# Finishing the rotary step one chunk later, and one exponential over two PSUM banks

## The chip, the cores and the metric

The kernel runs on the eight cores of one Trainium2 chip. The metric is device time in microseconds (us) of the slowest core. Each core has a tensor engine (PE, with a separate row PEld for loading weights), a vector engine (DVE), a scalar engine (ACT), a DMA-issuing engine for weights (POOL) and one for the other transfers (SP).

## The reference

One decoder layer, batch 4, 2048 tokens, width 4096:

- mod = SiLU(c) W_ada + b_ada, cut into six vectors of 4096
- h = RMSNorm(x) (1 + scale1) + shift1, then one projection of h to q, k, v (2048 columns each) and to three conv inputs (2048 each)
- rotary embedding on the two 64-wide halves of every q and k head (16 heads of 128): t1 cos - t2 sin, t2 cos + t1 sin
- differential attention: (softmax(q1 k1) - lambda softmax(q2 k2)) v under a causal mask, normed per head
- a gated depthwise conv of width 3, an output projection, a SwiGLU feed-forward part of width 11008, and a final RMSNorm

## The kernel before, in words

Two cores share a sequence; a core owns 1024 tokens and also computes k and v of the other 1024. The stages follow each other with barriers between them: modulation, norm and projection of the other half (k, v only), norm and projection of the own half (q, k, v, conv), attention, output projection, feed-forward. Every engine executes its own list in program order. A small class (`Sched`) writes these lists and puts semaphore waits before an instruction; all instructions are issued by one line, L135, so the profile names that line for all of them and the tiles tell them apart. Buffers are taken from rings: `get` hands out a slot and the token that frees it.

**Weights** come through a ring of three slots (`wload`, L309), fetched and cast by POOL. A tile of w_in is 4096 rows by 256 columns, so it holds two heads. POOL may load a slot again when the PE instruction that was last when the slot was released has ended (`wring.release(wi, S.last("pe"))`, L559).

**The rotary step** (`rope_chunk`, L513) runs for every head and for each of two groups of 512 tokens: 32 chunks of k for the other half, then 32 of q and 32 of k for the own half, 96 in all. One chunk is 32 accumulating matmuls (128x512) into one of four PSUM banks; ACT copies the sum to a bf16 tile T (a ring of two); PE multiplies T by a permutation (`permb`, held in `constb`) into one of two further banks; DVE forms T cos, the permuted tile times sin, and their sum; SP stores the result. PE's list has the permutation directly after the chunk's own 32 matmuls, ahead of the next chunk's. After the heads the v columns follow: 128x256 matmuls from the same weight ring.

**Attention** runs over tasks. For each head and each block of 128 queries (128 such blocks in all) there are two tasks of four key blocks from the other half, then the own key blocks up to the diagonal in tasks of up to four: 28 tasks a head, 448 in all. `phase_A` (L751) does a task's scores on PE, 256 columns for each key block (both halves of the differential pair), in two PSUM banks of a ring of two pairs; then ACT takes exp of the first bank into `p1t` and, if the task has more than two key blocks, exp of the second bank into `p2t`. For keys of the other half the exponential has a bias that is read from `flags_s`; otherwise it is 0. Both exponentials wait for the last score matmul. `phase_B` (L782) multiplies the exponentials with v, eight matmuls of 129 columns for four key blocks; the first four wait for the first exponential, the others for the second. The order is: scores of task t, exp of task t, then the v matmuls of task t-1. At the end of a query block a short chain runs on DVE and ACT (reciprocal, two scalings, Square, Ln, Exp, scaling; "the block's end" below), and a transpose on PE, which is put two tasks later (`flush_T`, L827). Every 18 tasks one group of the modulation (`ada_group`, L375) is put in: two weight tiles of w_ada and 32 matmuls of 512 columns.

Of the kernel before, what the change touches and what calls it, by code (L numbers as in the profile page):

```python
# [12 lines left out]
AF = mybir.ActivationFunctionType  # L13
ALU = mybir.AluOpType
# [162 lines left out]
def build(cfg):  # L177
# [32 lines left out]
    out = nc.dram_tensor("out", [TOWN, D], F32, kind="ExternalOutput").ap()  # L210
# [9 lines left out]
    S = Sched()  # L220
# [81 lines left out]
    permb = btake(128)  # L302
# [24 lines left out]
    try:  # L327
# [158 lines left out]
        def in_proj(half):  # L486
# [26 lines left out]
            def rope_chunk(wt, wtok, cc, head, is_q):  # L513
                for (t0, n) in groups:
                    bi, bank, bfree = pr.get()
                    ps = psum[:, bank, 0:n]
                    last = None
                    for k in range(KC):
                        last = S.op("pe", lambda e, ps=ps, k=k, t0=t0, n=n: e.matmul(ps, lhsT=wt[:, k, cc * 128:(cc + 1) * 128],
                                                                                     rhs=hT[:, k, t0:t0 + n], start=(k == 0), stop=(k == KC - 1)),  # L520
                                    deps=[wtok, bfree, t_h] if k == 0 else (), signal=(k == KC - 1))
                    ti, tslot, tfree = tring.get()
                    T = Tb[:, tslot, 0:n]
                    t1 = S.op("act", lambda e, T=T, ps=ps: e.activation(out=T, in_=ps, func=AF.Copy), deps=[last, tfree])
                    pr.release(bi, t1)
                    b2i, bank2, b2free = pr2.get()
                    ps2 = psum[:, bank2, 0:n]
                    t2 = S.op("pe", lambda e, ps2=ps2, T=T: e.matmul(ps2, lhsT=permb, rhs=T, start=True, stop=True), deps=[t1, b2free, t_c])
                    tm = tmpf[:, tslot, 0:n]
                    t3 = S.op("dve", lambda e, tm=tm, T=T, t0=t0, n=n: e.tensor_tensor(out=tm, in0=T, in1=cos_s[:, t0:t0 + n], op=ALU.mult),  # L530
                              deps=[t1, t_tab, tfree])
                    qi, qslot, qfree = qring.get()
                    qo = qst[:, qslot, 0:n]
                    t4 = S.op("dve", lambda e, qo=qo, ps2=ps2, t0=t0, n=n: e.tensor_tensor(out=qo, in0=ps2, in1=sin_s[:, t0:t0 + n], op=ALU.mult),
                              deps=[t2, qfree])
                    pr2.release(b2i, t4)
                    t5 = S.op("dve", lambda e, qo=qo, tm=tm: e.tensor_tensor(out=qo, in0=qo, in1=tm, op=ALU.add), deps=[t4, t3])
                    tring.release(ti, (t2, t5))
                    if is_q:
                        d1 = S.dma("sp", lambda e, qo=qo, t0=t0, n=n: e.dma_start(out=q1_scr[head, :, t0:t0 + n], in_=qo[0:64, :]),  # L540
                                   sem_q[qi], deps=[t5])
                        d2 = S.dma("sp", lambda e, qo=qo, t0=t0, n=n: e.dma_start(out=q2_scr[head, :, t0:t0 + n], in_=qo[64:128, :]),
                                   sem_q[qi], deps=[t5])
                        qring.release(qi, d2)
                        store_toks.append(d2)
                    else:
                        d1 = S.dma("sp", lambda e, qo=qo, t0=t0, n=n: e.dma_start(out=k_scr[head, :, tok0 + t0:tok0 + t0 + n], in_=qo),
                                   sem_q[qi], deps=[t5])
                        qring.release(qi, d1)
                        store_toks.append(d1)  # L550

            for (off, is_q) in ((QOFF, True), (KOFF, False)):
                if is_q and half == 0:
                    continue
                for c0 in range(0, QKW, WNC):
                    wt, wtok, wi = wload(wsrc(w_in, 0, KC, off + c0, WNC), KC, WNC)
                    for cc in range(WNC // 128):
                        rope_chunk(wt, wtok, cc, (c0 // 128) + cc, is_q)
                    wring.release(wi, S.last("pe"))  # L559
            for c0 in range(0, AW, WNC):  # L560
                wt, wtok, wi = wload(wsrc(w_in, 0, KC, VOFF + c0, WNC), KC, WNC)
                for tb in range(NB):
                    bi, bank, bfree = pr.get()
                    ps = psum[:, bank, 0:WNC]
                    last = None
                    for k in range(KC):
                        last = S.op("pe", lambda e, ps=ps, k=k, tb=tb: e.matmul(ps, lhsT=hT[:, k, tb * 128:(tb + 1) * 128], rhs=wt[:, k, :],
                                                                                start=(k == 0), stop=(k == KC - 1)),
                                    deps=[wtok, bfree, t_h] if k == 0 else (), signal=(k == KC - 1))
                    vi, vslot, vfree = vring.get()  # L570
                    vo = vst[:, vslot, :]
                    eng = "act" if tb % 2 == 0 else "dve"
                    if eng == "act":
                        t1 = S.op("act", lambda e, vo=vo, ps=ps: e.activation(out=vo, in_=ps, func=AF.Copy), deps=[last, vfree])
                    else:
                        t1 = S.op("dve", lambda e, vo=vo, ps=ps: e.tensor_copy(out=vo, in_=ps), deps=[last, vfree])
                    pr.release(bi, t1)
                    r0 = tok0 + tb * 128
                    d1 = S.dma("sp", lambda e, vo=vo, r0=r0, c0=c0: e.dma_start(out=v_scr[r0:r0 + 128, c0:c0 + WNC], in_=vo), sem_v[vi], deps=[t1])
                    vring.release(vi, d1)  # L580
                    store_toks.append(d1)
                wring.release(wi, S.last("pe"))
# [120 lines left out]
        kh = car.bf([2, TALL])  # L703
        vraw = car.bf([2, TALL // 128, 128])
        vh = car.bf([2, TALL // 128, 129])
        p1t = car.bf([2, 512])
        p2t = car.bf([2, 512])
        o1n = car.f32([2, 128])
        osb = car.f32([2, 128])
        onb = car.bf([2, 128])  # L710
# [40 lines left out]
        def phase_A(tk):  # L751
            h, i, grp = tk["h"], tk["i"], tk["grp"]
            if h not in head_state:
                head_prologue(h)
            hs, tv = head_state[h]["hs"], head_state[h]["tv"]
            ng = len(grp)
            si, sp_, sfree = sring.get()
            banks = (2 * sp_, 2 * sp_ + 1)
            lastS = None
            for gi, (kb, oth, diag) in enumerate(grp):  # L760
                ps = psum[:, banks[gi // 2], (gi % 2) * 256:(gi % 2) * 256 + 256]
                lastS = S.op("pe", lambda e: e.matmul(ps, lhsT=kh[:, hs, kb * 128:(kb + 1) * 128], rhs=qq[:, hs, :, i * 128:(i + 1) * 128],
                                                      start=True, stop=not diag),
                             deps=[tv, sfree, t_init], signal=not diag)
                if diag:
                    lastS = S.op("pe", lambda e: e.matmul(ps, lhsT=identb, rhs=trimask2, start=False, stop=True), deps=[t_c])
            pi, pslot, pfree = pring.get()
            bias = flags_s[:, 0:1] if grp[0][1] else 0.0
            n1 = min(ng, 2) * 256
            n2 = max(ng - 2, 0) * 256  # L770
            pa = p1t[:, pslot, 0:n1]
            e1 = S.op("act", lambda e: e.activation(out=pa, in_=psum[:, banks[0], 0:n1], func=AF.Exp, scale=0.125, bias=bias),
                      deps=[lastS, pfree, t_c])
            e2 = e1
            if n2:
                pb = p2t[:, pslot, 0:n2]
                e2 = S.op("act", lambda e: e.activation(out=pb, in_=psum[:, banks[1], 0:n2], func=AF.Exp, scale=0.125, bias=bias),
                          deps=[lastS, pfree])
            sring.release(si, e2)
            tk.update(pi=pi, pslot=pslot, e1=e1, e2=e2)  # L780

        def phase_B(tk):  # L782
# [7 lines left out]
            pslot = tk["pslot"]  # L790
            lastPV = None
            for gi, (kb, oth, diag) in enumerate(grp):
                pt, ee = (p1t, tk["e1"]) if gi < 2 else (p2t, tk["e2"])
                for a in (0, 1):
                    st_ = tk["first"] and gi == 0 and a == 0
                    fin = tk["last"] and gi == len(grp) - 1
                    c0_ = (gi % 2) * 256 + a * 128
                    lastPV = S.op("pe", lambda e: e.matmul(O[:, a, :], lhsT=pt[:, pslot, c0_:c0_ + 128], rhs=vh[:, hs, kb, :],
                                                           start=st_, stop=fin, skip_group_check=True),
                                  deps=[ee, qs["ofree"], tv], signal=(gi == len(grp) - 1 and a == 1))  # L800
# [352 lines left out]
```

How the kernel before makes its waits and increments, by code:

```python
        def run(engobj, name):  # L128
            for (w, fn, inc, amt, srcl) in self.ops[name]:
                for key, val in w:
                    engobj.wait_ge(sems[key], val)
                if fn is None:
                    continue
                name_, a_, k_ = fn
                ins = getattr(engobj, name_)(*a_, **k_)
                LINEMAP[ins.ins.name] = srcl
                if inc is not None:
                    ins.then_inc(sems[inc], amt)
```

## Time and profile before

| what | value |
|---|---|
| time, median of 3 runs | 9251.76 us |
| the three runs | 9380.03, 9251.76, 8822.16 us |
| the profiled execution's own time | 8390.78 us |
| its span (core 7, the slowest of 8) | 8389.2 us |
| spans of the eight cores | 8260.6 to 8389.2 us |
| PE busy, ACT busy, DVE busy | 6982.3, 1063.6, 1771.1 us |
| DMA: moved, mean | 1080.45 MB, 129 GB/s |

The profile is of one execution. The busy time of PE is not PE at its peak, since matmuls overlap and their ends are modelled. "Idle before" is the time in which an engine stood still just before the instructions of a group, and the name behind the arrow is what ended that.

### The profile page before, as it was taken

The page shows a single profiled execution, that of the slowest core. Times are in us where ns is not written, and L with a number is a line of the kernel's source. Part 1 is how long each engine was busy: PE and PEld are TensorE (multiplying, and loading weights), DVE is VectorE, ACT ScalarE, POOL GpSimd, SP SyncE. Part 2 cuts the span into 40 slices and gives each one's busy share as a digit, 9 for nine tenths or more (in the row PEclk, how much of TensorE's full clock was granted, in tenths as well). Part 3 has the DMA queues.
Part 4 walks back from the last instruction along what each step waited for, and adds up shares of the span by engine and source line. Part 5 has one row for each costly group of instructions (what it writes and reads, how often), then busy time and mean ns, then how long its engine had stood idle before and what let it go on. Part 6 is the DMA issues. An engine that isn't in the chain of part 4 may idle for free.

```text
span 8389.2 us, 94578 instructions; the slowest of 8 cores (8260.6 to 8389.2 us)
## 1 busy us (share of the span) xinstructions
PE 6982.3 (83%) x39328; PEld 3734.3 (45%) x39328; DVE 1771.1 (21%) x3338; ACT 1063.6 (13%) x2215; POOL 685.6 (8%) x492
## 2 busy tenths in 40 slices
PE   2337967899788847777996999999995999999998
PEld 0123663358344335555883444444442444444443
DVE  0023123220111112222221222111224111222223
ACT  0022021000000036665002000000002000000001
POOL 0000000000000000000000111111110111111110
PEclk7669989999899979999998999999997999999999
DMA  9994774556777789999997999999998999999999
GB/s 126 136 151 78 87 126 74 82 83 94 91 92 95 98 116 141 139 139 135 150 137 124 141 147 144 146 144 146 151 149 174 134 145 143 149 149 142 145 147 160
DMA packets 1586707, 1080.45 MB, mean 129 GB/s; under 512 B 154992, under 2 KB 1572848, under 8 KB 1581552
## 3 DMA queue, kind: packets, MB, share of 16 engines
q0 software_dynamic: 1461888, 910.20, 88.7%
q1 hardware_dynamic: 124400, 164.20, 6.6%
q8 instruction: 319, 5.23, 0.2%
q14 instruction: 100, 0.82, 0.0%
HBM read 1925.75 MB, written 58.75 MB: 237 GB/s over the span
## 4 chain that ended last, share of the span: by engine, by line
PE 71%; DMA 17%; ACT 5%; issue 3%; DVE 3%; another core or an unknown queue 1%; SPq 0%; ACTq 0%; DVEq 0%; POOLq 0%
PE psum L135 71%; DMA wpool<-w_ada 5%; ACT arena L135 4%; DMA wpool<-w_gate 4%; DMA wpool<-w_down 3%; DMA wpool<-w_in 2%; DVE arena L135 2%; DMA arena<-xin 1%; DMA wpool<-w_up 1%; DVE consts L135 1%; ACT consts L135 1%; DMA arena<-x_scr 0%; DMA mod_scr<-consts 0%; SPq L135 0%
## 5 line engine op out<-in xcount | busy, mean ns | idle before, releaser
L135 PE MATMUL psum<-arena,wpool 128*128 128x512 bf16 (+1 forms) x18176 | 3792.8, 370 | 209.4 <-DMA wpool<-w_in 144.7
L135 PE MATMUL psum<-wpool,arena 128*128 128x256 bf16 (+1 forms) x15232 | 2520.5, 329 | 419.5 <-DMA wpool<-w_ada 315.5
L135 PEld LDWEIGHTS psum<-arena,wpool 128*128 128x128 bf16 x18176 | 1711.0, 98 | 2261.9 <-issue 285.1
L135 PEld LDWEIGHTS psum<-wpool,arena 128*128 128x128 bf16 x15232 | 1506.7, 99 | 1420.7 <-issue 564.3
L135 DVE TENSOR_TENSOR arena<-psum,arena 128x512 f32<-128x512 f32 (+3 forms) x988 | 640.5, 648 | 3755.8 <-PE psum L135 3738.8
L135 ACT ACTIVATE arena<-psum 128x512 bf16<-128x512 f32 (+3 forms) x700 | 368.5, 549 | 5483.9 <-PE psum L135 5201.7
L135 PE MATMUL psum<-arena 128*128 128x129 bf16 (+1 forms) x4800 | 509.7, 253 | 294.3 <-ACT arena L135 200.6
L135 DVE TENSOR_TENSOR arena<-arena 128x512 f32<-128x512 f32 (+2 forms) x832 | 542.0, 651 | 841.3 <-ACT arena L135 592.0
L135 PEld LDWEIGHTS psum<-arena 128*128 128x128 bf16 x4800 | 365.9, 104 | 431.2 <-issue 396.2
L135 ACT ACTIVATE arena<-psum,consts 128x512 bf16<-128x512 f32 (+1 forms) x896 | 463.2, 588 | 272.1 <-PE psum L135 269.0
L135 PE MATMUL psum<-consts,arena 128*128 128x128 f32 x768 | 140.4, 362 | 348.6 <-DVE arena L135 345.9
L135 ACT ACTIVATE arena<-arena 128x128 f32<-128x128 f32 (+1 forms) x160 | 156.0, 975 | 1330.6 <-DMA arena<-x_scr 560.5
L135 PEld LDWEIGHTS psum<-consts,arena 128*128 128x128 f32 x768 | 131.2, 196 | 358.4 <-issue 357.9
L135 POOL DMA_DIRECT2D wpool<-w_ada x96 | 111.3, 1160 | 1951.4 <-PE psum L135 1940.4
L135 POOL DMA_DIRECT2D wpool<-w_up x92 | 154.2, 1676 | 1384.0 <-PE psum L135 1384.0
L135 POOL DMA_DIRECT2D wpool<-w_in x64 | 107.2, 1675 | 1703.4 <-PE psum L135 1703.4
L135 POOL DMA_DIRECT2D wpool<-w_gate x92 | 154.1, 1675 | 1044.9 <-PE psum L135 1044.9
L135 POOL DMA_DIRECT2D wpool<-w_down x128 | 131.8, 1030 | 1148.4 <-PE psum L135 1148.4
L135 DVE TENSOR_SCALAR arena<-psum,consts 128x128 bf16<-128x128 f32 (+1 forms) x512 | 171.8, 390 | 63.4 <-PE psum L135 63.1
L135 DVE TENSOR_TENSOR arena<-psum,consts 128x512 f32<-128x512 f32 x48 | 33.2, 692 | 677.9 <-PE psum L135 677.9
L135 DVE SCALAR_TENSOR_TENSOR arena<-arena,consts 128x128 bf16<-128x128 f32 (+2 forms) x168 | 122.0, 726 | 177.3 <-ACT consts L135 164.4
L135 PE MATMUL psum<-arena,constb 128*128 128x512 bf16 x96 | 36.1, 376 | 96.5 <-ACT arena L135 96.5
(28 smaller groups left out, 531.6 us busy)
## 6 DMA issues: line engine op xcount, KB each, us to landing
wpool<-w_ada POOLq DMA_DIRECT2D x96, 2048.0 KB, 35.1
wpool<-w_gate POOLq DMA_DIRECT2D x80, 2048.0 KB, 23.2
wpool<-w_up POOLq DMA_DIRECT2D x80, 2048.0 KB, 23.7
wpool<-w_down POOLq DMA_DIRECT2D x96, 1408.0 KB, 17.6
wpool<-w_in POOLq DMA_DIRECT2D x64, 2048.0 KB, 26.2
wpool<-w_down POOLq DMA_DIRECT2D x32, 1280.0 KB, 12.0
arena<-xin SPq DMA_DIRECT2D x16, 2048.0 KB, 8.5
wpool<-w_out POOLq DMA_DIRECT2D x16, 2048.0 KB, 27.6
```

What stands on the lines that cost most here:

```text
L135: ins = getattr(engobj, name_)(*a_, **k_)
```

## The change

In `in_proj`, what a rotary chunk does after ACT's copy (the permutation on PE, the three DVE operations, the stores) becomes a function `rope_finish`, which is called one chunk later: after the next chunk's 32 matmuls and its copy have been put into the lists. The last chunk is finished before the v columns.

In attention the two exponentials of a task become one over up to 1024 columns, which lie in two neighbouring PSUM banks, and `p1t` and `p2t` become one tile `ptl`. All v matmuls of a task wait for that one exponential.

```diff
                     t1 = S.op("act", lambda e: e.activation(out=T, in_=ps, func=AF.Copy), deps=[last, tfree])
                     pr.release(bi, t1)
-                    b2i, bank2, b2free = pr2.get()
...
+                    if pending_rope:
+                        pending_rope.pop(0)()
+                    pending_rope.append(lambda T=T, t1=t1, ti=ti, tslot=tslot, tfree=tfree, t0=t0, n=n, head=head, is_q=is_q:
+                                        rope_finish(T, t1, ti, tslot, tfree, t0, n, head, is_q))
+
+            def rope_finish(T, t1, ti, tslot, tfree, t0, n, head, is_q):
+                b2i, bank2, b2free = pr2.get()
+                ps2 = psum[:, bank2, 0:n]
+                t2 = S.op("pe", lambda e: e.matmul(ps2, lhsT=permb, rhs=T, start=True, stop=True), deps=[t1, b2free, t_c])
+                tm = tmpf[:, tslot, 0:n]
+                t3 = S.op("dve", lambda e: e.tensor_tensor(out=tm, in0=T, in1=cos_s[:, t0:t0 + n], op=ALU.mult), deps=[t1, t_tab, tfree])
...
+                t4 = S.op("dve", lambda e: e.tensor_tensor(out=qo, in0=ps2, in1=sin_s[:, t0:t0 + n], op=ALU.mult), deps=[t2, qfree])
+                pr2.release(b2i, t4)
+                t5 = S.op("dve", lambda e: e.tensor_tensor(out=qo, in0=qo, in1=tm, op=ALU.add), deps=[t4, t3])
+                tring.release(ti, (t2, t5))
...
                         rope_chunk(wt, wtok, cc, (c0 // 128) + cc, is_q)
                     wring.release(wi, S.last("pe"))
+            while pending_rope:
+                pending_rope.pop(0)()
...
-            n1 = min(ng, 2) * 256
-            n2 = max(ng - 2, 0) * 256
-            pa = p1t[:, pslot, 0:n1]
-            e1 = S.op("act", lambda e: e.activation(out=pa, in_=psum[:, banks[0], 0:n1], func=AF.Exp, scale=0.125, bias=bias),
-                      deps=[lastS, pfree, t_c])
+            nn = ng * 256
+            pa = ptl[:, pslot, 0:nn]
+            sview = psum[:, banks[0]:banks[0] + 2, :].rearrange("p a b -> p (a b)")[:, 0:nn]
+            e1 = S.op("act", lambda e: e.activation(out=pa, in_=sview, func=AF.Exp, scale=0.125, bias=bias), deps=[lastS, pfree, t_c])
             e2 = e1
-            if n2:
-                pb = p2t[:, pslot, 0:n2]
-                e2 = S.op("act", lambda e: e.activation(out=pb, in_=psum[:, banks[1], 0:n2], func=AF.Exp, scale=0.125, bias=bias),
-                          deps=[lastS, pfree])
...
-                pt, ee = (p1t, tk["e1"]) if gi < 2 else (p2t, tk["e2"])
+                pt, ee = ptl, tk["e1"]
```

## Rows read from the trace of the kernel before

**Rows 1.** The page's chain that ended last: share of the span by engine.
```profile
PE 71%; DMA 17%; ACT 5%; issue 3%; DVE 3%; another core or an unknown queue 1%; SPq 0%; ACTq 0%; DVEq 0%; POOLq 0%
```
**Rows 2.** Busy time by stretch, own-half rotary and attention: engines, granted clock, DMA share, GB/s.
```profile
1300.00:1832.00 532.00, 467.56 (x2111) 203.13 (x2111) 130.75 (x190) 38.22 (x64) 25.14 (x15) 1.00 0.54 77
3045.00:3945.00 900.00, 685.71 (x5834) 457.71 (x5835) 239.29 (x856) 576.44 (x1345) 56.39 (x48) 0.93 0.96 134
```
**Rows 3.** The page's groups, permutation: count, busy us, mean ns, idle before, releaser.
```profile
L135 PE MATMUL psum<-arena,constb 128*128 128x512 bf16 x96 | 36.1, 376 | 96.5 <-ACT arena L135 96.5
```
**Rows 4.** Timeline of one rotary chunk: start us, length us, engine, instructions, idle before.
```profile
750.16 0.60 ACT L135 ACTIVATE arena<-psum 128x512 bf16<-128x512 f32 x1 [7.69 <-PE psum L135]
...
751.11 0.38 PE L135 MATMUL psum<-arena,constb 128*128 128x512 bf16 x1 [1.09 <-ACT arena L135]
...
751.32 7.07 PE L135 MATMUL psum<-arena,wpool 128*128 128x512 bf16 x32
```
**Rows 5.** Chain in order of time, first and last permutation of each half: start, length.
```profile
684.89 7.30 PE psum L135 x33
...
941.83 223.96 PE psum L135 x2049
...
1309.60 7.30 PE psum L135 x33
...
1832.07 310.06 PE psum L135 x2561
```
**Rows 6.** DMA issues, both rotary stretches: count, KB each, median us to landing.
```profile
wpool<-w_in POOLq DMA_DIRECT2D x7, 2048.0 KB, 27.3
...
wpool<-w_in POOLq DMA_DIRECT2D x15, 2048.0 KB, 18.8
```
**Rows 7.** Groups by shape in attention (3045 to 3945 us), columns as in rows 3.
```profile
L135 PE MATMUL psum<-arena 128*128 128x129 bf16 x3200 | 324.5, 232 | 205.7 <-ACT arena L135 200.6
L135 ACT ACTIVATE arena<-psum,consts 128x512 bf16<-128x512 f32 x512 | 321.9, 679 | 164.8 <-PE psum L135 162.0 <-issue 0.7
...
L135 PE MATMUL psum<-wpool,arena 128*128 128x512 bf16 x768 | 174.3, 386 | 0.0
...
L135 ACT ACTIVATE arena<-psum 128x512 bf16<-128x512 f32 x256 | 141.8, 599 | 69.0 <-PE psum L135 67.3
...
L135 ACT ACTIVATE arena<-psum 128x256 bf16<-128x256 f32 x64 | 24.6, 385 | 5.9 <-PE psum L135 5.7
```
**Rows 8.** Waits in attention: who waited for whom, us in total, times, longest.
```profile
PE psum L135 <- ACT arena L135: 200.6, 377, 2.1
...
ACT arena L135 <- DVE arena L135: 53.2, 109, 2.0
```
**Rows 9.** Chain of waits from 3209 to 3262 us, by engine and tile.
```profile
by line: PE psum L135 50.5%; ACT arena L135 15.0%; issue 13.9%; DVE arena L135 9.7%; DVE consts L135 5.2%; ACT consts L135 4.6%; DVEq L131 0.7%; ACTq L131 0.7%
```
**Rows 10.** Timeline of attention, exp pair at 3210.72 us and PE after it.
```profile
3210.72 1.25 ACT L135 ACTIVATE arena<-psum,consts 128x512 bf16<-128x512 f32 x2
...
3211.53 1.17 PE L135 MATMUL psum<-arena 128*128 128x129 bf16 x8 [1.62 <-ACT arena L135]
...
3212.49 0.31 PE L135 MATMUL psum<-constb,arena 128*128 128x128 bf16 x1
```
**Rows 11.** Timeline of attention, exp pairs from 3292.31 us and PE after them.
```profile
3292.31 1.25 ACT L135 ACTIVATE arena<-psum,consts 128x512 bf16<-128x512 f32 x2
3293.45 1.08 ACT L135 ACTIVATE arena<-psum 128x512 bf16<-128x512 f32 x2
...
3293.12 0.39 PE L135 MATMUL psum<-arena 128*128 128x129 bf16 x4 [1.36 <-ACT arena L135]
3293.70 0.39 PE L135 MATMUL psum<-arena 128*128 128x129 bf16 x4 [0.19 <-ACT arena L135]
3293.93 0.22 PE L135 MATMUL psum<-constb,arena 128*128 128x128 bf16 x1
```
**Rows 12.** DMA issues in attention, w_ada: count, KB each, median us to landing.
```profile
wpool<-w_ada POOLq DMA_DIRECT2D x45, 2048.0 KB, 32.3
```

More of the change, by code:

```diff
@@ L523, in rope_chunk @@
                     T = Tb[:, tslot, 0:n]
-                    t1 = S.op("act", lambda e, T=T, ps=ps: e.activation(out=T, in_=ps, func=AF.Copy), deps=[last, tfree])
+                    t1 = S.op("act", lambda e: e.activation(out=T, in_=ps, func=AF.Copy), deps=[last, tfree])
                     pr.release(bi, t1)
-                    b2i, bank2, b2free = pr2.get()
-                    ps2 = psum[:, bank2, 0:n]
-                    t2 = S.op("pe", lambda e, ps2=ps2, T=T: e.matmul(ps2, lhsT=permb, rhs=T, start=True, stop=True), deps=[t1, b2free, t_c])
@@ L529, in rope_chunk @@
[L529 to L550, printed above, removed]
+                    if pending_rope:
+                        pending_rope.pop(0)()
@@ new lines, in rope_chunk @@
+                    pending_rope.append(lambda T=T, t1=t1, ti=ti, tslot=tslot, tfree=tfree, t0=t0, n=n, head=head, is_q=is_q:
[6 more added lines that the diff above has]
+                t3 = S.op("dve", lambda e: e.tensor_tensor(out=tm, in0=T, in1=cos_s[:, t0:t0 + n], op=ALU.mult), deps=[t1, t_tab, tfree])
+                qi, qslot, qfree = qring.get()
+                qo = qst[:, qslot, 0:n]
+                t4 = S.op("dve", lambda e: e.tensor_tensor(out=qo, in0=ps2, in1=sin_s[:, t0:t0 + n], op=ALU.mult), deps=[t2, qfree])
+                pr2.release(b2i, t4)
+                t5 = S.op("dve", lambda e: e.tensor_tensor(out=qo, in0=qo, in1=tm, op=ALU.add), deps=[t4, t3])
+                tring.release(ti, (t2, t5))
+                if is_q:
+                    d1 = S.dma("sp", lambda e: e.dma_start(out=q1_scr[head, :, t0:t0 + n], in_=qo[0:64, :]), sem_q[qi], deps=[t5])
+                    d2 = S.dma("sp", lambda e: e.dma_start(out=q2_scr[head, :, t0:t0 + n], in_=qo[64:128, :]), sem_q[qi], deps=[t5])
+                    qring.release(qi, d2)
+                    store_toks.append(d2)
+                else:
+                    d1 = S.dma("sp", lambda e: e.dma_start(out=k_scr[head, :, tok0 + t0:tok0 + t0 + n], in_=qo), sem_q[qi], deps=[t5])
+                    qring.release(qi, d1)
+                    store_toks.append(d1)
@@ L552, in in_proj @@
+            pending_rope = []
             for (off, is_q) in ((QOFF, True), (KOFF, False)):
@@ L705, in build @@
         vh = car.bf([2, TALL // 128, 129])
-        p1t = car.bf([2, 512])
-        p2t = car.bf([2, 512])
+        ptl = car.bf([2, 1024])
         o1n = car.f32([2, 128])
@@ L796, in phase_B @@
                     fin = tk["last"] and gi == len(grp) - 1
-                    c0_ = (gi % 2) * 256 + a * 128
+                    c0_ = gi * 256 + a * 128
                     lastPV = S.op("pe", lambda e: e.matmul(O[:, a, :], lhsT=pt[:, pslot, c0_:c0_ + 128], rhs=vh[:, hs, kb, :],
```

## The prediction

> **What bounds the kernel now.** I read the page's chain that ended last first: 71% of it is PE and 17% is DMA; ACT has 5% [rows 1]. The change touches only the rotary chunks and attention, so those two stretches decide. In the rotary stretch of the own half the granted clock is 1.00 (2.4 GHz) and DMA is busy 0.54 of the time [rows 2]: PE is the bound there, with a hole in it. The groups of the page show the hole: PE stood idle 96.5 us before the 96 permutations, always for ACT's copy [rows 3]. In the timeline of one chunk the copy begins at 750.16, the permutation at 751.11 after 1.09 us of idle PE, and the next 32 matmuls only behind it [rows 4].
>
> Attention is another kind of stage. Over 900 us PE is busy 686 and ACT 576, that is 64%, at a granted clock of 0.93 [rows 2]: neither is full. The chain of waits goes round: PE 50.5%, ACT's arena work 15.0%, "issue" (hand-over) 13.9%, DVE the rest with the small ACT operations [rows 9]. One turn is: exp of the second task of a query block, its v matmuls, transpose, scores, the v matmuls of the own keys, then the block's end on DVE and ACT, which stands in ACT's list ahead of the next block's second exp. PE waited 200.6 us for ACT, in 377 waits [rows 8]. The matmuls of w_ada never waited for anything (idle 0.0, [rows 7]), so its loads, 32.3 us each to land [rows 12], are just in time.
>
> **The rotary part, step by step.** Between the first and the last permutation of the other half lie 31 periods, 941.83 - 684.89 = 256.94 us; of the own half 63 periods, 1832.07 - 1309.60 = 522.47 us [rows 5]. That is 8.29 us a chunk in both. What PE itself needs: 32 matmuls take 7.07 us with the last one's 0.376 in it [rows 3, 4], so one follows the other by (7.07 - 0.376) / 31 = 0.216 us, and 33 of them (the permutation has the same shape) take 7.13 us. With T ready a whole chunk earlier, the period falls from 8.29 to 7.13, by 1.16 us. Ninety-four periods gain: 94 x 1.16 = 109 us. The last chunk of each half still waits for its copy before v, as now. The low bound is the idle time alone, 94/96 of 96.5 us = 94 us, if the modelled end of a matmul explains the rest. I take 109, since the period is measured from start to start.
>
> What is moved along: the three DVE operations and the stores on SP come one chunk later. They fill a small part of 7.13 us (DVE was busy 130.75 of 532 us, [rows 2]), T and the banks have two slots each, and SP holds only these stores, so nothing queues behind them; cost 0. Without that cover it would be a wait of PE for the second bank, of the size of today's hole. On POOL a weight slot comes free a little earlier, because the last PE instruction of a tile is now the permutation of the chunk before, which need not wait. The weights must come faster: a tile is used up in 4 x 7.13 = 28.5 us in place of 33.2. They land in a median of 27.3 and 18.8 us [rows 6], with up to two tiles on their way while one is used. The v columns already run at that pace: their 2048 matmuls, eight tiles, fill 224 us without a hole [rows 5], 28 us a tile. Cost 0.
>
> **The exponential, step by step.** A 512-column exp without the bias read takes 0.599 us, a 256-column one 0.385 [rows 7]: 0.836 ns a column. So a 1024-column exp with bias takes 0.679 + 0.428 = 1.107 us against 1.25 for the pair [rows 10], 0.143 saved; there are 256 such pairs (half of the 512 in [rows 7]). Without bias it takes 0.599 + 0.428 = 1.027 against 1.08 [rows 11], 0.053 saved, for 128 pairs (32 of them 512 + 256; taken alike). ACT is relieved of 36.6 + 6.8 = 43 us.
>
> This is not what the chain gets. The added wait is that of the first four v matmuls, which now stand for the whole exp; behind them in PE's list are the transpose, the next scores and the own v matmuls, and for those DVE's block end waits. At the last of the twelve places between 3209 and 3300 us (the turn's critical exp) the pair begins at 3292.31, four v matmuls fill the time before the second exp ends, four more begin at 3293.70, and the transpose at 3293.93 [rows 11]; four of them take 0.23 us. Fused, the exp ends at 3292.31 + 1.107 = 3293.42, PE starts 0.14 us later (3293.70 less the pair's end, 3293.56), and eight matmuls end at 3294.02: 0.09 later than now. At the first of the twelve PE runs slower after its wait: eight matmuls take 0.96 us, from 3211.53 to 3212.49 [rows 10], so that the second exp is ready when they get there. Fused they would begin at 3210.72 + 1.107 + 0.14 = 3211.97, 0.44 later than now. Of the twelve, seven are like the last, three like the first, and two between, which I take at 0.25. The mean is (7 x 0.09 + 2 x 0.25 + 3 x 0.44) / 12 = 0.20 us, and with 128 query blocks +26 us. The other exps are mostly covered: that of a block's first task ends before the block's end arrives from DVE, for which ACT waited 109 times [rows 8]. Bounds: -43 if all that ACT saves is on the path, 128 x 0.44 = +56 if PE is slow after each wait. I take +25, the count of the rows.
>
> The row says ACT is 64% busy while PE waits for it. The Trainium skill (Perfetto Trace Analysis, Optimizing Scalar/DVE Operations) says that grouping pays on a saturated engine, and that where the engine is not saturated but makes others wait, breaking instructions up may let work end sooner; by that rule this half of the change is a loss, and the rows agree with it.
>
> **Sum.** -109 + 25 = -84 us against the profiled execution's 8390.78 (span 8389.2): 8307 us, 1.0% less; bounds -153 and -38. The three runs shown are all longer than that execution, 8822 to 9380, median 9251.76. I have no row that says why, so the ratio 0.990 is carried over to the median: 9160 us.
>
> **Rivals.**
> 1. *ACT is the path in attention.* For it: PE's 377 waits for ACT. Against it: 64% busy, and the chain's hand-overs. It gives -109 - 43 = -152 us, 8239 (1.8%). The Trainium skill (ScalarE: Activation LUTs, What ACT_TABLE_LOAD costs) gives a fixed part of 280 ns with a bias pointer and 186 without, of which 93 overlap, so 187 and 93 ns a pair; as an estimate by that page the saving would be 60 us where the rows give 43, and the total -169.
> 2. *Slower: the PE clock in attention falls.* The fused exp makes one long wait of two short ones, and after the longer waits the rows already show v matmuls at half the pace. PE's part of the chain is 0.505 x 900 = 455 us [rows 2, 9], at 0.93 worth 423 at full clock. At a granted 0.70 it becomes 604, +149; with the +25 and the rotary gain, 8391 + 65 = 8456. It decides from 423 / (455 + 84) = 0.785 downwards. Against it: the total idle hardly grows, and rotary with 1 us holes kept 1.00.
> 3. *The rotary gain does not come*, because the weight or a bank becomes the wait at the shorter period. Then only +25 remains: 8416. Against it stands the v stretch.
>
> **Numbers.** Forecast 0.62, the first rival 0.18, the second 0.10, the third 0.10. Two per cent, about what a measurement of this kernel can tell from no change, is 168 us. No case alone crosses it, but the first stops just short, and runs that lie 6% apart can push a case over: I let 0.13 of the forecast and 0.09 of the first rival end beyond on the fast side, and 0.07 in all, mostly of rivals two and three, on the slow side. So faster 0.22, same 0.71, slower 0.07. The range must hold the spread of the runs more than that of the cases: from 8290 (the best execution shown, less about 100) to 9300 (the highest run less 84).
>
> **What would show it.** In the rotary stretches the idle before the permutations falls from 96.5 us to about 2, and the period to 7.13. In attention ACT's busy time falls by about 43 us, the exps are 1.11 and 1.03 us long, PE's waits for ACT become fewer and longer, the span of the stage grows by some 25 us, and the clock stays near 0.93. A shorter attention stage, a clock below 0.8, or new waits for w_in would prove me wrong.

## The result and the profile after

The changed kernel takes 0.9893 of the time of the one before, 95% interval 0.9866 to 0.9921: 1.1% less. In microseconds, 8773.45 median of 23 runs (lowest 8286.76) against 8448.36 median of 23 (lowest 8382.8). In about half of all executions, of either kernel, the cores of one die or of both have a granted clock of 0.78 to 0.91 in place of 0.93 and take up to 14% longer, for a reason that no run here shows, so these medians say little, and this ratio, like the ratios and times of whole kernels below, is taken from the other executions. The profiled execution of the changed kernel took 8391.8 us, with a granted clock of 0.917 to 0.925 on the second die; the rows below are those of core 0, which has 0.932, and core 0 of the profiled execution of before (0.931) stands against it.

The busy time by stretch of core 0 after: the rotary chunks of the other half, those of the own half, attention. The columns are PE, PEld, DVE, ACT, POOL, granted clock, DMA share and GB/s, as in [rows 2].

```profile
656.00:884.00 228.00, 227.86 (x1055) 103.14 (x1055) 60.28 (x91) 18.71 (x32) 11.75 (x7) 1.00 0.63 87
1240.00:1697.00 457.00, 455.78 (x2111) 206.46 (x2111) 124.73 (x190) 38.22 (x64) 25.19 (x16) 1.00 0.65 90
2897.00:3806.00 909.00, 646.02 (x5811) 452.05 (x5809) 239.49 (x856) 527.12 (x959) 56.48 (x48) 0.93 0.94 132
```

PE now fills the rotary stretches. The own half's 64 chunks take 457 us against 531 on the same core before, the other half's 228 against 266: 112 us in all. The chain of core 0 after, in order of time, shows each rotary stretch as one piece of PE work, where there was one piece a chunk in [rows 5]:

```profile
656.01 227.66 PE psum L135 x1054
884.65 223.96 PE psum L135 x2049
...
1240.54 455.58 PE psum L135 x2110
1697.11 310.06 PE psum L135 x2561
```

1054 matmuls in 227.66 us are 0.216 us each, so a period of 33 is 7.13 us. The timeline of a chunk (core 0 after) has the permutation at the head of a chunk without a wait, with the copy of the chunk just ended running beside it; compare [rows 4]:

```profile
705.43 0.38 PE L135 MATMUL psum<-arena,constb 128*128 128x512 bf16 x1
705.43 6.79 PEld L135 LDWEIGHTS psum<-arena,wpool 128*128 128x128 bf16 x32
705.64 7.07 PE L135 MATMUL psum<-arena,wpool 128*128 128x512 bf16 x32
705.74 0.60 ACT L135 ACTIVATE arena<-psum 128x512 bf16<-128x512 f32 x1 [6.53 <-PE psum L135]
```

The idle before the permutations ([rows 3]: 96.5 us, 96 times) is now that of the two chunks that are finished before v, in the tile's list for core 0 after:

```profile
  ACT arena L135: 1.6, 2
```

Attention went the other way. Its length is taken from the first to the last of the 128 matmuls that add the diagonal mask, one in each query block; the same 128 matmuls bound it in every kernel below. Here core 0 before and then core 0 after (minimum, median and longest duration in ns, then the starts of the first and the last):

```profile
L135 PE MATMUL psum<-constb x128: 272/273/421, 3035.9 to 3916.7; 128*128 128x256 bf16 x128
```
```profile
L135 PE MATMUL psum<-constb x128: 272/273/421, 2897.3 to 3799.8; 128*128 128x256 bf16 x128
```

880.8 us became 902.5. The mean of the eight cores is 881.3 before and 901.8 after: +20.5 us (core by core it is +16 to +25). The groups and the waits of core 0 after, in attention, as in [rows 7, 8]:

```profile
L135 PE MATMUL psum<-arena 128*128 128x129 bf16 x3195 | 282.9, 234 | 255.2 <-ACT arena L135 253.3
L135 ACT ACTIVATE arena<-psum,consts 128x1024 bf16<-128x1024 f32 x255 | 282.0, 1106 | 180.4 <-PE psum L135 178.6
...
L135 ACT ACTIVATE arena<-psum 128x1024 bf16<-128x1024 f32 x96 | 97.6, 1017 | 58.6 <-PE psum L135 58.5
```
```profile
PE psum L135 <- ACT arena L135: 253.3, 247, 2.5
...
ACT arena L135 <- DVE arena L135: 76.4, 128, 2.1
```

The same stretch of core 0 before, its busy times and then PE's wait for ACT:

```profile
3035.00:3944.00 909.00, 696.39 (x5980) 471.36 (x5978) 242.81 (x865) 573.35 (x1343) 56.39 (x48) 0.94 0.95 136
```
```profile
PE psum L135 <- ACT arena L135: 199.0, 375, 2.1
```

The fused exponentials last 1.106 and 1.017 us. ACT's busy time in attention fell by 46 us (573.35 to 527.12 on core 0), and PE waits for ACT less often, 247 times against 375 on that core before, but for longer, 253.3 us against 199.0. One turn in the timeline of core 0 after, to set against [rows 11]:

```profile
3087.02 1.10 ACT L135 ACTIVATE arena<-psum,consts 128x1024 bf16<-128x1024 f32 x1
...
3088.26 0.62 PE L135 MATMUL psum<-arena 128*128 128x129 bf16 x8 [1.40 <-ACT arena L135]
3088.72 0.22 PE L135 MATMUL psum<-constb,arena 128*128 128x128 bf16 x1
```

From the start of the exp to the transpose it is 1.70 us; in [rows 11] it was 3293.93 - 3292.31 = 1.62. All eight v matmuls now stand behind the exp, where four had been done beside its second half. Read in this way for every block behind the first, on all eight cores, the mean goes from 2.10 to 2.21 us, +0.11, which is 14 us for 128 blocks; the medians are the 1.62 and 1.70 of the turns shown.

So the sum is -112 + 21 = -91 us of some 8390, which is 0.989 and agrees with the ratio.

### The profile page after: what moved, and what is told of

It reads as the page before. It is cut to its first block, busy times and chain, and to the rows that moved or that the text cites. A ratio compares the mean times of both kernels' runs of the same rounds, so it can differ in the third digit from the quotient of the medians.

```text
span 8389.8 us, 93294 instructions; the slowest of 8 cores (8224.5 to 8389.8 us)
## 1 busy us (share of the span) xinstructions
PE 6998.8 (83%) x38812; PEld 3758.2 (45%) x39328; DVE 1763.3 (21%) x3338; ACT 1017.7 (12%) x1831; POOL 685.6 (8%) x492
## 4 chain that ended last, share of the span: by engine, by line
PE 70%; DMA 19%; ACT 5%; DVE 3%; issue 2%; another core or an unknown queue 1%; SPq 0%; DVEq 0%; ACTq 0%; POOLq 0%
PE psum L135 70%; DMA wpool<-w_gate 5%; DMA wpool<-w_ada 5%; ACT arena L135 4%; DMA wpool<-w_up 3%; DVE arena L135 2%; DMA wpool<-w_in 2%; DMA wpool<-w_down 1%; DMA arena<-xin 1%; DVE consts L135 1%; ACT consts L135 1%; DMA mod_scr<-consts 0%; DMA arena<-x_scr 0%; SPq L135 0%
## 5 line engine op out<-in xcount | busy, mean ns | idle before, releaser
L135 PE MATMUL psum<-arena,wpool 128*128 128x512 bf16 (+1 forms) x17809 | 3840.7, 374 | 241.5 <-DMA wpool<-w_in 138.2
L135 ACT ACTIVATE arena<-psum 128x512 f32<-128x512 f32 (+5 forms) x572 | 360.5, 631 | 5470.7 <-PE psum L135 5234.1
L135 PE MATMUL psum<-arena 128*128 128x129 bf16 (+1 forms) x4800 | 472.7, 253 | 348.6 <-ACT arena L135 254.0
L135 ACT ACTIVATE arena<-psum,consts 128x128 bf16<-128x128 f32 (+1 forms) x640 | 424.6, 721 | 288.3 <-PE psum L135 286.2
L135 DVE CAST arena<-psum 128x256 bf16<-128x256 f32 x64 | 27.2, 425 | 416.1 <-PE psum L135 285.5
```

What stands on the lines that cost most here:

```text
L135: ins = getattr(engobj, name_)(*a_, **k_)
```

## The experiments

Attention lengths are means over the eight cores of the profiled execution, measured as above; ratios are against the kernel before, run beside it on the same chip. Where one core's line is shown, it is core 0, with the columns of the two lines on attention above.

**The two halves alone.** `rope_only` has the later finishing and the two exponentials of before:

```diff
-            e1 = S.op("act", lambda e: e.activation(out=pa, in_=sview, func=AF.Exp, ...), deps=[lastS, pfree, t_c])
+            e1 = S.op("act", lambda e: e.activation(out=pa, in_=psum[:, banks[0], 0:n1], ...), deps=[lastS, pfree, t_c])
...
+                e2 = S.op("act", lambda e: e.activation(out=pb, in_=psum[:, banks[1], 0:n2], ...), deps=[lastS, pfree])
```

> Only the rotary half of the change; attention with two exponentials as before. Theory (both halves act alone and add up: rotary -109 us, fused exp +21 us): about 111 us less than before, ratio 0.987; attention, from the first to the last diagonal mask matmul, stays at 881 us as in before (mean of its eight cores). Rival (the longer attention stage of the changed kernel comes from what the rotary half shifts, other timing of the w_ada loads, and not from the exponential): attention is 902 us here too, and the ratio 0.989.

Measured: ratio 0.9886 (0.9869 to 0.9903), attention 882.7 us.

```profile
L135 PE MATMUL psum<-constb x128: 271/273/421, 2940.6 to 3822.6; 128*128 128x256 bf16 x128
```

The interval does not part the two ratios expected, nor this kernel from the changed one (0.9893), but attention does: it stays at the length of before, so its growth in the changed kernel is not a shift that the rotary half brings about.

`exp_only` is the opposite, the rotary chunks of before and the fused exponential:

```diff
-                    if pending_rope:
-                        pending_rope.pop(0)()
...
+                    t2 = S.op("pe", lambda e, ps2=ps2, T=T: e.matmul(ps2, lhsT=permb, rhs=T, start=True, stop=True), deps=[t1, b2free, t_c])
```

> Only the exponential half of the change; rotary as before. Theory: slower than before by 21 us, ratio 1.0025, attention 902 us, idle before the permutations still 96.5 us. Rival (it is the rotary half that makes attention longer): attention 881 us, ratio 1.000. Second rival (ACT is the path): attention 840 us, ratio 0.995.

Measured: attention 903.4 us, as the theory has it; the idle time before the permutations on core 0 is 95.8 us, as before.

```profile
L135 PE MATMUL psum<-constb x128: 272/273/421, 3018.1 to 3922.5; 128*128 128x256 bf16 x128
```

No ratio can be given: it would rest on a single execution, of 8469.24 us against 8381.0 to 8401.68 of before, which is longer than attention's +22 us accounts for. Most of the rest lies behind attention (the mean time from the last mask matmul to the end is 4468 us, 4431 in the profiled execution of before), in stages that the edit does not touch and that scatter: `rope_only` has 4456 there. Its total is left out of the argument.

**Where in attention the loss sits.** `pair_second` gives the exp of each block's second task (the one behind the block's end in ACT's list) back its two halves, and leaves the other exponentials fused. `fuse_second` does the reverse: its `fuse` has no `not (...)` around the condition. The edit of `pair_second`:

```diff
+            fuse = not (grp[0][1] and not tk["first"])
+            parts = [(0, nn)] if fuse else [(0, min(nn, 512)), (512, nn)]
...
-                pt, ee = ptl, tk["e1"]
+                pt, ee = ptl, tk["e1"] if gi < 2 else tk["e2"]
```

> The changed kernel, but the second task of each query block (the exp behind the block's end) has two exponentials again, each awaited by its own v matmuls; all other exponentials stay fused. Theory (the loss sits at this one exp, 128 times): attention falls from 902 us to 881 or a little below (870 to 883). Rival (each fused exp costs its share, 384 of them): only a third is got back, attention 895 us.

> The opposite: only the second task's exponential of each query block is fused, all others are pairs. Theory: the whole loss stands, attention 900 to 908 us. Rival: a third of the loss, 888 us.

Measured: attention 892.4 us for `pair_second` (cores 4 to 7; the other four, whose granted clock is 0.90 to 0.91, have 896.6 to 900.2, and all eight 895.3) with a ratio of 0.9901 (0.9872 to 0.9930), and 897.1 us for `fuse_second`. Against `rope_only`'s 882.7 the second exp alone costs 14 us, which is what the 0.11 us a block above come to, and the other 256 fused exps together cost 10. The theory that all of it sits at the second exp falls; the rival, an equal share for each, would be 7 and 14 us, and the runs have it nearer the other way round. The two costs do not add up, though: 14 and 10 are 24, and the changed kernel has 19 more than `rope_only`. The timeline of a head's fifth block shows where `pair_second` loses. This block has five own key blocks, so that its full own task is followed by a task of a single key block, and the v matmuls of the full own task come right behind the mask matmul in `rope_only` (core 5):

```profile
3459.16 0.27 PE L135 MATMUL psum<-constb 128*128 128x256 bf16 x1
3459.26 1.85 PE L135 MATMUL psum<-arena 128*128 128x129 bf16 x18
```

In `pair_second` (core 5, the same block) they wait for the whole fused own exp:

```profile
3423.74 1.40 ACT L135 ACTIVATE arena<-psum 128x1024 bf16<-128x1024 f32 x2
...
3424.38 0.27 PE L135 MATMUL psum<-constb 128*128 128x256 bf16 x1
3424.90 1.61 PE L135 MATMUL psum<-arena 128*128 128x129 bf16 x18 [0.25 <-ACT arena L135]
```

The bulk of `pair_second`'s loss lies there: from the mask matmul of a head's fifth block to that of its sixth the mean of cores 4 to 7 is 8.10 us against 7.73 in `rope_only`, +0.37, sixteen times, 6 us; of the other seven distances none grows by as much as 0.2. In the changed kernel this place is not open. There the second exp, fused too, lets PE come to the mask matmul so late that the own exp has nearly ended (core 5, the same block):

```profile
3443.20 1.01 ACT L135 ACTIVATE arena<-psum 128x1024 bf16<-128x1024 f32 x1
...
3444.07 0.27 PE L135 MATMUL psum<-constb 128*128 128x256 bf16 x1
3444.35 1.61 PE L135 MATMUL psum<-arena 128*128 128x129 bf16 x18
```

The same distance is 7.88 us there and 7.84 in `fuse_second` (means of eight cores). What the changed kernel has above `fuse_second`, some 5 us in all, lies between the masks of a head's first and second block: 6.30 us against 6.06, sixteen times. Which exp makes it there was not tested.

**Cutting the loop.** In the loop named in the prediction the second exp stands behind the block's end in ACT's list. `late_fused` is the changed kernel with Square, Ln, Exp and DVE's last scaling (`t5` to `t8`) issued one task later, by `block_end` from a list `pending_E`; `late_pair` is the same on `rope_only`:

```diff
-            t5 = S.op("act", lambda e: e.activation(out=junk4, in_=ob, func=AF.Square, accum_out=sc[:, 3:4]), deps=[t4])
...
+            pending_E.append((sc, ob, onb[:, es_, :], t4, h, i, ei))
...
                 phase_A(tasks[t_i])
+            block_end()
             if t_i >= 1:
```

> The changed kernel, with the ACT operations and the last DVE operation of a query block's end put one task later, behind the next block's second exponential. Theory (attention turns in a loop: second exp, its v matmuls, the own v matmuls, block end, next second exp): the exp no longer waits for the block's end, the loop is cut, and attention falls from 902 us by 50 to 100, until the w_ada loads (24 groups, some 33 us each, 800 us) or ACT (527 us busy plus the stretches in which PE does modulation) stop it; waits of PE for w_ada may appear. Rival (the w_ada loads set the pace already, at 0.95 busy DMA): attention stays above 890 us.

> The rotary half, two exponentials, and the block's end one task later. Theory: attention falls below 881 us by a like amount as with the fused exp. If in the cut loop ACT's throughput decides, the fused exp wins over the pair here by up to 46 us (what ACT saves); if the wait of the first v matmuls still decides, the pair wins by about 20 us; if the w_ada loads decide, the two are equal within 5 us.

Measured: `late_fused` 815.4 us of attention, ratio 0.9839 (0.9784 to 0.9894); `late_pair` 813.9 us, ratio 0.9798 (0.9780 to 0.9816). Core 0 of each:

```profile
L135 PE MATMUL psum<-constb x128: 272/273/418, 2930.1 to 3750.3; 128*128 128x256 bf16 x128
```
```profile
L135 PE MATMUL psum<-constb x128: 272/273/417, 2939.3 to 3764.7; 128*128 128x256 bf16 x128
```

Both fall by more than 65 us, from 901.8 and 882.7, so the loop was what set attention's length. A part of the fall comes through the clock: attention's granted clock rises from 0.94 on that core before to 0.98 and 0.97, and with half of 881 us in PE's part of the chain ([rows 9]) 0.94 to 0.98 is, by estimate, 18 us. The two are equal within 5 us, the expected mark of w_ada's loads, but only in the mean: the cores lie between 804 and 852 us, and between 801 and 825. The waits and the chain of `late_fused` (core 0), in attention, have what before had not, PE waiting for w_ada:

```profile
PE psum L135 <- ACT arena L135: 146.1, 253, 1.5
...
PE psum L135 <- DMA wpool<-w_ada: 34.9, 11, 6.6
```
```profile
by line: PE psum L135 37.0%; DMA wpool<-w_ada 34.4%; ACT arena L135 20.0%; issue 5.3%; DVE arena L135 1.7%; DVE consts L135 0.8%; ACT consts L135 0.5%; ACTq L131 0.2%; DVEq L131 0.1%; POOLq L131 0.0%
```

**Fewer groups of the modulation in attention.** `late_fused_ada` and `late_pair_ada` leave 16 of the 24 groups in attention; the kernel's loop over the output projection takes up the other 8:

```diff
-        ADA_ATT = NGRP
+        ADA_ATT = NGRP - GPM
```

> As late_fused (815 us of attention), with 16 groups of the modulation in place of 24 inside attention; the other 8 go between the tiles of the output projection. Theory (w_ada's loads, 24 x 34 = 816 us, set late_fused's pace): attention falls by the 8 groups' own 57 us of PE and further, to 700 to 740 us, with PE's waits for w_ada near 0; the output projection grows by 60 to 120 us. Rival (another wait takes over at once): attention 755 us or more.

> As late_pair, with 16 groups of the modulation inside attention. Here neither the block's end nor w_ada should be the pace. If ACT's throughput decides now, the fused exp's attention is shorter than this one's by 20 to 45 us; if the first v matmuls' wait still decides, this one is the shorter by about 20; if PE decides, equal within 5.

Measured: attention 746.3 us fused and 751.8 us with pairs. Eight groups less cost 69 and 62 us less, and no wait of PE for w_ada is left. The groups' own matmuls are 57 us of that (8 times 7.07), so the loads had been a bound, but one only 12 and 5 us above the next. The fused kernel's length lies between the 740 of the theory and the 755 of the rival. With the wait for w_ada and the block's end both out of the way, fusing gains 5.5 us of the some 40 that ACT saves, which is none of the three outcomes expected and nearest to "equal". The windows of attention on core 0 (`late_fused_ada`, then `late_pair_ada`; columns as above) show neither engine full:

```profile
2911.20:3658.10 746.90, 558.44 (x5502) 392.44 (x5500) 219.39 (x821) 503.65 (x953) 34.79 (x30) 0.97 0.66 110
```
```profile
2910.10:3661.00 750.90, 576.02 (x5503) 394.36 (x5500) 219.39 (x820) 544.26 (x1333) 34.78 (x30) 0.99 0.70 110
```

What sets the pace now was not tested. The chain of `late_fused_ada` (core 0) goes to and fro between the two engines, an exp and then the v matmuls and scores that waited for it:

```profile
3647.20 1.00 ACT arena L135
...
3648.33 1.13 PE psum L135 x13
...
3649.55 1.12 ACT arena L135
...
3650.80 1.75 PE psum L135 x21
```

As whole kernels they lose: `late_fused_ada` has the ratio 1.0162 (1.0133 to 1.0192), and `late_pair_ada`, by a single execution, takes 8528.26 us. The expected growth of the output projection, 60 to 120 us, was far too small: from the last mask matmul to the end it is 4811 us for `late_fused_ada` against 4468 for `late_fused`, 343 more. On core 0 PE waits for w_out in the output projection, 187.0 us in 7 waits, where `late_fused` has no such wait, and the chain has PE standing at each pair of w_out tiles:

```profile
PE psum L135 <- DMA wpool<-w_out: 187.0, 7, 28.0
```
```profile
3742.98 32.45 DMA wpool<-w_out
3775.68 29.38 PE psum L135 x256
3806.65 25.49 DMA arena<-xin
3845.88 33.02 DMA wpool<-w_out
```

The version that beats both kernels is `late_pair`: later finishing of the rotary chunks, two exponentials, the block's end one task later. Its four executions took 8213.55 to 8237.23 us, those of before beside them 8381.0 to 8401.68. Its interval and that of `late_fused` overlap, so that fusing in the cut loop is not shown to cost anything.

## Why the prediction was right and wrong

- **Rotary, -109 us:** right. 112 us on core 0, a period of 7.13 us, no wait for weights: PE's pieces are unbroken while the core moves 87 and 90 GB/s. Taking the period from start to start, and not the idle time alone (94 us), was the better of the two bounds.
- **Cost 0 for DVE, SP and POOL:** right; no new wait appears in the rotary stretches.
- **ACT saves 43 us:** 46 measured, with durations of 1.106 and 1.017 us for 1.107 and 1.027 estimated.
- **Attention +25 us:** right in sign and, partly by luck, in size, +20.5. The whole +25 was counted at the second exp, at 0.20 us a block; there it is 0.11 us a block, 14 us in all, for the quick turn ([rows 11], 0.08 measured for 0.09 worked out) is the median, and the mean leaves little room for the slow one, which was priced at 0.44 in three of twelve places. The other exps, which I had put at nothing as covered, make up the difference: by themselves they cost 10 us, on top of the second exp some 5. `late_pair` and `late_fused` show that the loop through the block's end was the bound; the time that ACT saves did not shorten it.
- **The sum, -84 us or 0.990:** measured 0.9893. (The row count gives 26 where the sum takes 25, and the low bound is -152, not -153; neither matters.)
- **9160 us, the step that failed:** the carrying over of the ratio to the median of three runs. The profiled execution's 8390.78 us was the level to come back to: the runs of that kernel that enter the ratios take 8378.55 to 8419.7 us, and the three that I took as the level lie 5 to 12% above it. The runs of the changed kernel that enter the ratio take 8286.76 to 8321.00 us, and 8391.8 for the profiled one, next to the 8307 that stood in the sum itself; the step from there to 9160 had no row behind it, as the prediction said, and was wrong by a tenth. The range had the same fault: it was drawn around those three runs, up to 9300, and its low end of 8290 lies above the 8238 to which the sum's own bounds reach and above the shortest run.
- **First rival (ACT is the path):** fell. Even with the loop cut and w_ada relieved, fusing brings 5.5 us. The Trainium skill (Perfetto Trace Analysis, Optimizing Scalar/DVE Operations) says that where ScalarE or VectorE is not saturated but holds other engines up, breaking up instructions may let work end sooner. The trace of the changed kernel agrees: ACT is 58% busy in attention and PE's waits for it grew by 54 us.
- **Second rival (clock):** did not come; attention's granted clock is 0.93, 0.94 before on that core.
- **Third rival (the rotary gain does not come):** did not come.

## What to carry to other kernels

When a short step on the busiest engine waits for the result of what that engine has just done, put it behind the next piece of work; its price and its gain can be read from one period of the timeline. Two instructions made into one save time on their engine, here 46 us; where another engine consumes the first half while the second is made, the consumer now waits for the whole, and if that wait lies in the loop that sets the pace, the stage grows. Before such an edit, follow the loop once round: here the four small operations between two exponentials were worth 69 us, and the exponentials themselves, fused, minus 21.

## What the runs showed that was not expected

Several bounds lay close behind each other in attention: with the loop cut, PE waited for w_ada's loads at 815 us, and without those waits it would, by the estimate above, have stood only 5 to 12 us lower. Moving a third of those loads into the output projection, a stage in which PE had not waited for w_out, cost the kernel five times what it spared in attention (343 against 69 us), although the matmuls of the eight groups themselves take only 57 us.
